# The order of two small operations and one large one on VectorE in a transformer's norms

### What does this kernel compute?

```python
def layer_norm(x, w=None, b=None):
    mu = jnp.mean(xf, -1, keepdims=True)
    var = jnp.mean(jnp.square(xf - mu), -1, keepdims=True)
    y = (xf - mu) * lax.rsqrt(var + NORM_EPS)      # then y * w + b where given
def modulate(x, shift, scale):
    return layer_norm(x) * (1.0 + scale) + shift
def post_norm(x, y, w, b):
    return layer_norm(ALPHA * x + y, w, b)
# for each of the 2 layers, the same for ctx (not in the last layer)
    y_l, y_c = mixer(modulate(x, sh1, sc1), modulate(ctx, csh1, csc1), ...)
    x = post_norm(x, g1 * y_l, ln1_w[layer], ln1_b[layer])
    x = post_norm(x, g2 * swiglu(modulate(x, sh2, sc2), ...), ln2_w[layer], ln2_b[layer])
```

### Which lines change?

In each step of norm_steps up to the last tile's, the remainder of tile i-3 is issued after the reciprocal and scale of tile i-2 and not ahead of them. In the steps behind that it stood there already.

```diff
                 for step in range(len(tiles) + 3):
-                    if step <= len(tiles):
-                        low_part(step - 3)
                     for s in (2, 1, 0):
                         n = step - s
-                        if s == 1 and step > len(tiles):
+                        if s == 1:
                             low_part(step - 3)
                         if not 0 <= n < len(tiles):
                             continue
```

### What did one profiled run look like?

One profiled execution on the slowest core, in us unless ns is written; L12 is line 12 of the kernel. 1 busy time (PEld: TensorE's weight loads), 2 busy tenths in 40 slices (PEclk: granted clock), 3 DMA queues, 4 the chain that ended last, 5 costly groups with the idle time before them and its releaser, 6 DMA issues. The chain is left out here.

```text
span 1816.0 us, 23167 instructions
## 1 busy us (share of the span) xinstructions
PE 1695.2 (93%) x9198; PEld 1381.8 (76%) x9198; DVE 874.5 (48%) x1264; ACT 459.4 (25%) x956; POOL 792.0 (44%) x780
## 2 busy tenths in 40 slices
PE   5999899999899999999999969898999699999997
PEld 3887666557799997799998758685727688778885
DVE  4353244656862513554454684734476621340048
ACT  5411465521600002100002153126531400210021
POOL 3443001511464543544444444520143497677772
PEclk8999899999989999999999989999999899999999
DMA  9111034302162411244642211210112363233321
GB/s 358 55 57 60 20 127 152 96 1 70 48 185 82 128 60 46 70 123 133 192 156 72 64 46 42 75 47 17 49 50 70 93 174 104 82 93 93 100 98 47
DMA packets 157297, 164.96 MB, mean 91 GB/s; under 512 B 6414, under 2 KB 111742, under 8 KB 156934
## 3 DMA queue, kind: packets, MB, share of 16 engines
q1 hardware_dynamic: 136566, 121.40, 21.6%
q10 hardware_dynamic: 20624, 42.09, 7.0%
HBM read 161.37 MB, written 2.10 MB: 90 GB/s over the span
## 5 line engine op out<-in xcount | busy, mean ns | idle before, releaser
L623 POOL TENSOR_SCALAR ring_hi<-stage 128x512 fp32r<-128x512 f32 x368 | 266.6, 725 | 708.6 <-PE ps L660 680.9
L626 POOL TENSOR_TENSOR ring_lo<-stage,ring_hi 128x512 fp32r<-128x512 f32 x368 | 510.1, 1386 | 30.7
L658 PE MATMUL ps<-act_hi,ring_hi 128*128 128x384 f32 (+2 forms) x1168 | 405.4, 347 | 0.6 <-POOL ring_lo L626 0.6
L659 PE MATMUL ps<-act_lo,ring_hi 128*128 128x384 f32 (+2 forms) x1168 | 403.1, 345 | 0.0
L660 PE MATMUL ps<-act_hi,ring_lo 128*128 128x384 f32 (+2 forms) x1168 | 402.9, 345 | 0.0
L658 PE MATMUL ps<-ring_hi,act_hi 128*128 128x512 f32 (+1 forms) x748 | 298.8, 400 | 17.7 <-DVE act_lo L1730 9.1
L660 PE MATMUL ps<-ring_hi,act_lo 128*128 128x512 f32 (+1 forms) x748 | 291.4, 390 | 0.0
L659 PE MATMUL ps<-ring_lo,act_hi 128*128 128x512 f32 (+1 forms) x748 | 291.2, 389 | 0.0
L658 PEld LDWEIGHTS ps<-act_hi,ring_hi 128*128 128x128 f32 x1168 | 222.5, 190 | 13.9 <-POOL ring_lo L626 0.8
L659 PEld LDWEIGHTS ps<-act_lo,ring_hi 128*128 128x128 f32 x1168 | 222.4, 190 | 12.9
L660 PEld LDWEIGHTS ps<-act_hi,ring_lo 128*128 128x128 f32 x1168 | 222.2, 190 | 13.1
(11 more groups left out here) (216 smaller groups left out, 1957.9 us busy)
## 6 DMA issues: line engine op xcount, KB each, us to landing
stage<-in_w_gate_up_dram SPq DMA_DIRECT2D x88, 512.0 KB, 5.0
mod_stage<-in_w_mod_dram ACTq DMA_DIRECT2D x56, 512.0 KB, 4.2
stage<-in_w_in_dram SPq DMA_DIRECT2D x18, 1024.0 KB, 5.1
stage<-in_w_down_dram SPq DMA_DIRECT2D x16, 1024.0 KB, 4.9
stage<-in_w_mod_dram SPq DMA_DIRECT2D x12, 1024.0 KB, 5.3
start_mod<-in_w_mod_dram SPq DMA_DIRECT2D x8, 1024.0 KB, 12.2
stage<-in_w_down_dram SPq DMA_DIRECT2D x8, 768.0 KB, 4.3
stage<-in_w_out_dram SPq DMA_DIRECT2D x16, 256.0 KB, 4.6
```

Of the source, the lines that this page charges most:

```text
L623: nc.gpsimd.tensor_scalar(ring_hi[:, g % RING, :], stage[:, par, j * 512:(j + 1) * 512], 1.0, 0.0, ALU.mult, ALU.add).then_inc(w_hi, 1)
L626: nc.gpsimd.tensor_tensor(ring_lo[:, g % RING, :], stage[:, par, j * 512:(j + 1) * 512], ring_hi[:, g % RING, :].bitcast(F32), ALU.subtrac ...
L658: nc.tensor.matmul(o, a_hi, b_hi, start=first, stop=False)
L659: nc.tensor.matmul(o, a_hi, b_lo, start=False, stop=False)
```

### How long did it take before?

| what | value |
|---|---|
| time, median of 3 runs | 1818.13 us (1816.22 to 1820.87) |
| the profiled execution's own time | 1817.81 us |
| its span in the trace | 1816.0 us |
| mean granted clock of TensorE | 0.969 |
| TensorE (PE) busy | 1695.2 us, 93% |
| VectorE (DVE) busy | 874.5 us, 48% |
| GpSimd (POOL) busy | 792.0 us, 44% |
| ScalarE (ACT) busy | 459.4 us, 25% |

### What was predicted before the run?

TensorE, busy for 93% of the span, was taken to bound the kernel; gains of 2.4, 1.6 and 0 us in three norms summed to 4.0 us off 1818.13, giving 1814.0 us, range 1811.0 to 1818.0.

### What happened to the run time?

Run time stayed within half a per cent, down by 0.48%.

| what | before | after |
|---|---|---|
| median time, 11 runs each | 1818.13 us (1815.24 to 1824.99) | 1809.62 us (1806.79 to 1813.77) |
| ratio, 95% interval | | 0.9952 (0.994 to 0.9965) |
| the profiled execution's own time | 1817.81 us | 1806.79 us |
| its span | 1816.0 us | 1805.0 us |
| its mean granted clock of TensorE | 0.969 | 0.976 |

The change saves 8.5 us between the medians, 0.48% by the ratio, where 4.0 us, 0.22%, were forecast. The two profiled executions differ by 11.0 us.

The account below looks back on a forecast made before the run.

Parts of the forecast that it names:

- Where TensorE waits for xn: In the norms, a tile's transposes wait for xn, which waits for the scale, held behind act_lo of the tile before.
- Layer 0's first norm, last tile: Its xn ends at 495.66 and transposes start at once, so earlier waits' gains are taken back there; gain about 0.
- Layer 1's first norm, forecast as 2.4 us: Layer 1, first norm: xn near 1416.4, second wait of 7.59 us ending about 2.4 us earlier, later transposes and matmuls following.
- 2.4 + 1.6 + 0 = 4.0 us: Gains of layer 1's first norm, layer 0's second and layer 0's first, summed: 0.22% of 1818.13 us.
- In layer 0's second norm the forecast was 1.6 us: Layer 0, second norm: each later scale overtakes an act_lo; the last xn wait, 4.84 us, shortens by about 1.6 us.
- the 0 for layer 0's first norm: Layer 0, first norm: VectorE's chain ends no earlier, so gain about 0.
- the strongest way to the other side: All three norms pay: quieter VectorE operations in layer 0's first norm give another 2 us, 1812.0 us; over 0.3% faster, 0.25.
- VectorE runs there without a break and ends no earlier: Layer 0, first norm: VectorE has no idle time, so its chain ends no earlier; gain about 0.

### Why was the prediction wrong?

**The main cause of the measured outcome.** The kernel is faster by 8.5 us because in three norms the scale no longer waits behind act_lo, so that xn and TensorE's transposes come earlier. With only the reciprocal moved, and the scale left behind act_lo, the kernel took as long as before (ratio 1.0, 0.9987 to 1.0014). That gain has two parts. In executions of equal granted clock, 0.974 or more, the changed kernel takes 1809.3 us and the unchanged one 1813.4 us: 4.1 us. The rest is that the changed kernel's executions have that higher clock far more often, 14 of 17 against 23 of 87. With the changed kernel's shares, 14/17 and 3/17, the unchanged kernel's two means (1813.4 and 1818.3) would make 1814.3 us, not 1817.0 us. So of the 7.1 us between the means of all these executions, some 2.7 us are the clock's and 4.4 us are left. This split is an estimate from the executions' clocks, as no run held the clock fixed. The shares speak for the higher clock coming with the change: where only the reciprocal was moved, 4 of 12 executions had it, near the unchanged kernel's 23 of 87.

**What held.**
- Where TensorE waits for xn, and that the scale behind act_lo is why, held. ScalarE was forecast to start xn in layer 1's first norm at 1416.4; it started at 1416.32, with the profile after shifted so that the norm's first transposes fall together. In all, the waits for xn fell from 35.5 to 28.0 us between two profiles.
- Layer 0's first norm, last tile: the forecast said that what the earlier waits give is taken back there. It is: a wait of 1.24 us stands where TensorE had come in time, and the norm's own stretch gives 0.5 us.
- Layer 1's first norm, forecast as 2.4 us, held in number only, and by luck. The second wait for xn ended 1.9 us earlier in every profile with this norm changed. What its stretch gave was 2.35 us in two profiles of the full change, with 13.7 us at half clock, but 1.1 us where only this norm was changed, with 17.1 us. And the profiles that gave 2.35 us lose 1.6 us again some 120 us later, in a stretch of 3.4 us at half clock that the others lack.

**What failed.** The step was the sum, 2.4 + 1.6 + 0 = 4.0 us as the whole of the outcome, which put the time within 0.3% with a chance of 0.70; the measured gain is 0.48%. It counted waits and held TensorE's clock fixed. The profile before showed the clock at half for 20.5 us in layer 0's second norm and for 17.1 us in layer 1's first. A matmul of 256 columns started every 0.12 us at full clock there and every 0.21 us at half. Shorter waits changed the stretches too. In layer 0's second norm the forecast was 1.6 us: 1.8 us came where the stretch at half clock stayed 20.5 us, and 2.8 us, with another 1.1 us behind it, in the profiles where it was 13.7 us. So the mechanism, an earlier xn by the moved scale, was right, and the term left out was the clock. That the sum of 4.0 us lies by the 4.1 us at equal clock is in part luck, as its terms do not stand one by one: the 0 for layer 0's first norm is against 0.5 us in that norm's stretch, and against some 5 us by one pair of times, since with every norm but this one changed the kernel gained 3.4 us and not 8.5.

**What the strongest way to the other side said.** It had another 2 us from VectorE operations that fall into quieter moments of GpSimd in layer 0's first norm. The time went further that way than its 1812.0 us, but that norm's VectorE gave 0.5 us and not 2. From its first scale to the end of its last act_lo it took 51.0 us before (449.75 to 500.78) and 50.5 us after (446.75 to 497.22): the longest act_lo fell from 2.05 to 1.61 us, and one scale rose from 0.25 to 0.81 us. So the forecast's step that VectorE runs there without a break and ends no earlier missed by these 0.5 us; it also stood idle for 0.86, 1.05 and 1.27 us by the last two tiles, before and after alike. Nor was the scale quieter in layer 1's first norm: 0.75 and 0.72 us in the profile after, where it ended at 1405.98 and 1416.39, within 0.01 us of the end of GpSimd's running split (1405.97 and 1416.38). This is also why the second xn there came only 1.9 us earlier, not 2.4. The Trainium skill, page "SBUF — State Buffer", section "SBUF: two separate sides", says that VectorE and GpSimd share a pair of ports, which one instruction holds until it ends. The trace agrees, by those two ends.

**What stays open.** Where the clock's part arises. Layer 0's first norm changed alone measured 4.5 us (ratio 0.9975, 0.9959 to 0.999), and everything but that norm 3.4 us (0.9981, 0.9968 to 0.9995), which says that this norm carries more than the 0.5 us of its own stretch. But layer 0's second norm alone measured 4.4 us, as much as both norms together, which says the opposite; and beside the 4.5 us the unchanged kernel was slower than at other times (median 1819.5 us, against 1815.8 to 1818.1 us). If the first norm carries more, the 200 us behind it are the likeliest place: there the four profiles with this norm changed lead the first profile of before by 3.0, 3.0, 4.4 and 6.1 us, and the six without (itself included) by 0, 0.1, 0.1, 1.3, 4.4 and 4.4. Those ranges overlap, and two profiles of the unchanged kernel alone differ there by 4.4 us. The Trainium skill, page "TensorE: Matmul & The Clock Gate", section "What's actually happening", says that the gate's timing does not start anew with the kernel, so that one kernel's clock differs between executions. Those two profiles agree: behind the same wait of 3.1 us the clock was at half for 10.2 us in one and 3.4 us in the other. So how the gain divides between the norms is not settled.

### What carries over to other kernels?

When an engine takes its work in order, put the small operation that another engine waits for ahead of the large one whose result is needed later; look for it in the chain of waits behind the engine that bounds the kernel. Where TensorE bounds the kernel, do not count shortened waits alone: look at the granted clock behind them, and give the range room on the side to which it would go. And do not take the difference of two profiles as the gain: here it was 11.0 us, of which 3.0 us lay ahead of the first instruction that was moved.

### What did the runs show of the hardware?

One kernel's executions differ in mean granted clock and in time with it: the unchanged kernel's times in twelve executions went from 1812.3 us at a clock of 0.974 to 1823.6 us at 0.964. In two profiles of that kernel part of such a difference stands behind one wait of TensorE, of 3.06 and 3.10 us: the clock was at half (1.2 of 2.4 GHz) for 10.2 us in one and for 3.4 us in the other.

The scale, an operation of VectorE on 128x1 elements, took 0.16 us in most places, and 0.37 to 1.25 us, over all ten profiles, where GpSimd's two-input split (ring_lo) was running when it started and had over 0.16 us left; each time it ended within 0.02 us of that split's end.
